# Token sums moved between matrix products, weight splits moved past query splits and V copies, in an 8-core decoder step

## The chip, the cores and the metric

The kernel runs on the 8 cores of one Trainium2 chip, every core with a program of the same shape on its own tokens. The metric is the device time of one execution, which is that of the slowest core, in microseconds (us). It was 1205.28 us (median of three executions, 1205.21 to 1206.91).

Each core has a matrix engine (PE; its weight loads are listed apart as PEld), a vector engine (DVE), a scalar engine (ACT), a general engine (POOL) and a queue for loads (SP). Each engine works through its own instructions in the order in which they are written; semaphores tie the engines together.

## What is computed

One inference step of a two-layer decoder. Layer 0 has RMS norm, one input projection for a retention mixer and a gated linear recurrence, an output projection and a SwiGLU feed-forward block. Layer 1 has RMS norm, query, key and value projections, an RMS norm per head, dilated window attention and again an output projection and a feed-forward block. Cut to what matters here:

```
def rmsnorm(x, g):
    return x * rsqrt(mean(x * x, -1) + EPS) * g          # layer 0's norm: the token sums of squares

q, k, v = split(rmsnorm(x) @ w_in, 3)                      # layer 1
q = head_rms(q, qg); k = head_rms(k, kg)                   # norm per head of 64
o = combine(dilated_band(q, k, v, d, w // d) for w, d in PATTERNS)     # prompt
os = combine(dilated_gather(qs, cache + k, cache + v, ...))            # samples
```

All is float32. A product of two float32 operands is made of three products of rounded halves: each operand is split into a high half (a rounded copy, made by ACT) and a low half (the difference, made by DVE).

## The kernel before, in words

**Weights.** The weights are 192 units of 128 x 1024. For each, SP loads 512 KB into a raw buffer (`load_unit`), ACT writes the high half (`feed_hi`, the copy on L329) and DVE the low half (`feed_lo`, the subtraction on L335). Raw buffers and pairs of halves are slots in a ring: a load waits for the low half of the slot's last unit, a high half for the products of the slot's last unit. Where `feed_hi` and `feed_lo` stand among the other instructions of ACT and DVE is written out by hand.

**Layer 0, its norm (stage 1).** ACT squares the inputs and DVE adds them into `NA.acc`. PE runs `first_tiles`: two tiles of products (j = 0, 1), eight steps k each; after the last step of tile 0 it runs `sums`: four passes with a matrix of ones that put the sums over features into banks 6 and 7, one narrow product for the eight sample tokens (L701), and nine token sums (L704: a 128 x 128 block of `acc` is the stationary operand, one column of ones the moving one). Then come the last nine products of tile 1, then `token_tile` 0, 1, 2 and so on. DVE turns the sums into means (L939 for banks 6 and 7, L941 to L944 for the rest), ACT takes roots, DVE refines them (`newton`) and scales the first tile with them (`lru_x(0)`, whose last instruction is L559; it raises `x_out`). Token tiles 0 and 1 overwrite banks 6 and 7 and wait for `n_rm`; token tile 2 overwrites a bank of tile 0 and waits for `x_out` 1.

**Layer 1, keys and queries (stage 5).** There are eight key tiles (n = 0 to 7, 600 columns) and eight query tiles (n = 8 to 15, 184 columns). For each, PE makes the products, two steps into the next tile it adds `sums` of the squares per head (L1641). ACT: `root(n-1)`, `square(n)`, `high(n-1)` (the high half of the normed tile), then `feed_hi` of the unit four ahead. DVE: `mean(n-1)` (L1775), `feed_lo`, `normed(n-1)` (three instructions of `newton`, then L1794), then `decode_columns(n-1)`: the sample tokens' columns copied to `KN8` (one copy, L1803) or `QB` (two copies, L1807).

**Layer 1, values and the start of the attention (stages 5 and 6).** Twenty value tiles (four groups g of five tiles t) follow. ACT copies each out of PSUM (`values`, L1754, semaphore `e_v`), and at t = 4 of each group first runs `feed_hi` of one unit; DVE runs `feed_lo` of it. After tile 18 ACT runs the exponential of the sample scores (L1764). Then the attention takes pairs v = 0 to 15: PE `scores(v)` (L1927), DVE `biased(2v)` and `biased(2v+1)` (L2091, the scores plus a row block of 206 KB of bias, semaphore `a_red`), ACT `probs`, PE `turn` (L1938). `scores(0)` waits for all twenty V copies, `scores(v)` for `a_red` 2v, so for both `biased` of the pair before. Sample steps stand between: step ("t", i) (L1969) is run in pairs 1, 2 and 3.

**POOL's queue.** POOL issues the loads of the bias blocks into six buffers (L2322). Ahead of block 3 it issues the four stores of the new values (`v_new`, 600 KB each, L2317), each after a wait for the V copies of its group (`e_v` 5, 10, 15, 20). Buffers 3 to 5 lie over operands of the value tiles, so their loads must come after `e_v` 20; blocks 6 and later wait for their buffer's last `biased`.

Of the kernel before, what the change touches and what calls it, by code (L numbers as in the profile page):

```python
# [27 lines left out]
NSM = 8  # L28
# [216 lines left out]
def build(nc, a):  # L245
# [284 lines left out]
    cs_in, q_rb, rb_at = sem("causal_in"), sem("q_decay_scaled"), sem("r_gathered")  # L530
    t_sum, t_rm, t_root, t_nw, t_kd = (sem("tok_a_" + x) for x in ("sums", "mean", "root", "newton", "decay_scaled"))
# [149 lines left out]
    def s1_pe(pe):  # L681
# [12 lines left out]
        def sums():  # L694
            acc = NA.acc
            pe.wait_ge(c_in, 16 * N_CONST)
            pe.wait_ge(n_add, 7)
            for bank, c0 in ((6, 0), (7, 512)):
                mm = pe.matmul(PS[:, bank, 0:512], ones, acc[:, c0:c0 + 512], start=True, stop=True)
            mm.then_inc(n_sum, 1)  # L700
            pe.matmul(PS[:, 2, TCH:TCH + NSM], ones, acc[:, SEQ:TA], start=False, stop=True, skip_group_check=True)  # L701
            for t in range(KT + 1):
                rows = P if t < KT else NSM
                mm = pe.matmul(PS[0:rows, 2, TCH + NSM + t:TCH + NSM + t + 1], acc[:, t * P:t * P + rows], ones[:, 0:1],  # L704
                               start=False, stop=True, skip_group_check=True)
# [210 lines left out]
    def s1_dve(dve):  # L916
# [21 lines left out]
        for bank, c0 in ((6, 0), (7, 512)):  # L938
            dve.tensor_scalar(NA.rm[:, c0:c0 + 512], PS[:, bank, 0:512], 1.0 / D, EPS, ALU.mult, ALU.add)  # L939
# [774 lines left out]
    def s5_act(act):  # L1714
# [19 lines left out]

        for n in range(2 * KT):
# [5 lines left out]
            if n:  # L1741
                high(n - 1)
            feed_hi(act, ahead(U_K1 + n))

        def values(n):
# [3 lines left out]
            if t == NT5 - 1:  # L1749
# [9 lines left out]
        high(2 * KT - 1)  # L1759
        for n in range(1, 4 * NT5):  # L1760
# [6 lines left out]
    def s5_dve(dve):  # L1767
# [29 lines left out]
        def decode_columns(n):  # L1797
            m = e_tile(n)[4]
            if n == 0:
                dve.wait_ge(m_z, 6)  # L1800
            dve.wait_ge(e_kn, n + 1)
            if n < KT:
                op = dve.tensor_copy(KN8[:, m, :], KN[n % 2][:, 0:NSM])  # L1803
            else:
                for e in range(2):
                    c = 2 * NSM * (m % 2) + e * NSM
                    op = dve.tensor_copy(QB[e * DH:(e + 1) * DH, m, c:c + NSM], KN[n % 2][e * DH:(e + 1) * DH, 0:NSM])  # L1807
            op.then_inc(e_q8, 1)

        for n in range(2 * KT):  # L1810
            if n == 1:
                norm_eps()
            if n:
# [3 lines left out]
                decode_columns(n - 1)  # L1817
# [5 lines left out]
        decode_columns(2 * KT - 1)  # L1823
        for n in range(4 * NT5):
# [3 lines left out]
            if t == NT5 - 1:  # L1828
# [51 lines left out]
    SMP = {1: [("t", 0)], 2: [("t", 1)], 3: [("t", 2)], 4: [("v", 0), ("v", 1)], 6: [("v", 2), ("v", 3)],  # L1880
# [194 lines left out]
    def s6_dve(dve):  # L2075
# [31 lines left out]
        feed_lo(dve, U_OUT1 + 2)  # L2107
# [4 lines left out]
        for v in range(LAST):  # L2112
# [7 lines left out]
            if v < N_PAIR:  # L2120
                biased(2 * v + 1)
            if 1 <= v <= N_PAIR:
# [66 lines left out]
    with ctx:  # L2189
# [82 lines left out]
        def _(pool):  # L2272
# [39 lines left out]
            for n in range(NU_):  # L2312
                if n == 3:
                    for g in range(4):
# [122 lines left out]
```

## Time and profile before

| | before |
|---|---|
| median of three executions | 1205.28 us |
| the profiled execution | 1207.1 us |
| its span, first to last instruction, slowest core (2) | 1205.3 us |
| spans of cores 0 to 7 | 1205.3, 1196.3, 1205.3, 1196.7, 1197.5, 1203.6, 1200.3, 1197.7 us |
| busy on core 2: PE / DVE / ACT / POOL | 1159.2 / 666.8 / 473.4 / 84.7 us |
| chain that ended last: PE / DVE / ACT / DMA | 83 / 10 / 4 / 2 % of the span |

The profiled execution took 1.8 us more than its span. The profile lists, for one core, each instruction with its line, engine and operands; what ended an engine's idle time is inferred from the semaphores. Times are counted from the span's start.

### The profile page before, as it was taken

The numbers are of one execution on the slowest core, as the hardware profiler recorded it, in microseconds if no ns is written. First come the engines' busy times: TensorE is split into PE (matmuls) and PEld (weight loads), VectorE is DVE, ScalarE is ACT, GpSimd is POOL, SyncE is SP. The second block draws the span as 40 slices with busy tenths as digits, with TensorE's granted clock in tenths as the row PEclk, the third lists the DMA queues.
The fourth block names the chain that finished last, engine by engine and source line by source line (L and its number), as shares of the span: only waits on it lengthen the run. The fifth ranks groups of instructions, "written<-read, shape, count | busy, mean of one in ns | idle before, by whom it ended". The sixth has DMA issues, their size and how long they took to land.

```text
span 1205.3 us, 19995 instructions; the slowest of 8 cores (1196.3 to 1205.3 us)
## 1 busy us (share of the span) xinstructions
PE 1159.2 (96%) x8502; PEld 1105.6 (92%) x8502; DVE 666.8 (55%) x1049; ACT 473.4 (39%) x729; POOL 84.7 (7%) x110
## 2 busy tenths in 40 slices
PE   5999999899999999999999999999999898899998
PEld 5999999668999999999999999999888787889998
DVE  5875377556465444422444444446751354898873
ACT  6554544322342222211222223333432476666751
POOL 0000010100000000000000000012210121013300
PEclk9999999899999999999999999999899899889999
DMA  9311152500333222232222232223356575657781
GB/s 276 100 36 36 36 172 71 153 1 1 114 105 88 71 88 77 81 88 73 83 74 88 70 88 88 71 71 99 106 178 204 175 202 150 230 202 239 238 251 38
DMA packets 38840, 138.94 MB, mean 115 GB/s; under 512 B 5080, under 2 KB 6648, under 8 KB 37984
## 3 DMA queue, kind: packets, MB, share of 16 engines
q1 hardware_dynamic: 34448, 119.31, 32.0%
q0 software_dynamic: 4304, 18.36, 5.2%
q8 instruction: 67, 1.10, 0.4%
q14 instruction: 21, 0.17, 0.0%
HBM read 131.70 MB, written 5.95 MB: 114 GB/s over the span
## 4 chain that ended last, share of the span: by engine, by line
PE 83%; DVE 10%; ACT 4%; DMA 2%; issue 1%; SPq 0%; ACTq 0%; DVEq 0%
PE psum L358 33%; PE psum L1360 12%; PE psum L392 11%; PE psum L369 8%; PE psum L371 3%; DVE w_lo L335 3%; PE psum L1050 3%; PE psum L717 2%; ACT w_hi L329 1%; PE psum L1036 1%; PE psum L691 1%; PE psum L1255 1%; PE psum L1927 1%; PE psum L1938 1%; PE psum L1688 1%
## 5 line engine op out<-in xcount | busy, mean ns | idle before, releaser
L335 DVE TENSOR_TENSOR w_lo<-w_raw,w_hi 128x1024 fp32r<-128x1024 f32 x192 | 235.2, 1227 | 153.2 <-ACT w_hi L329 151.0
L329 ACT ACTIVATE w_hi<-w_raw 128x1024 fp32r<-128x1024 f32 x192 | 201.1, 1051 | 118.4 <-PE psum L1360 79.4
L358 PE MATMUL psum<-f_hi,w_hi 128*128 128x300 f32 (+1 forms) x896 | 205.4, 305 | 2.1 <-DVE qk_normed L1794 2.1
L358 PE MATMUL psum<-f_hi,w_lo 128*128 128x300 f32 (+1 forms) x896 | 200.8, 299 | 0.0
L358 PE MATMUL psum<-f_lo,w_hi 128*128 128x300 f32 (+1 forms) x896 | 199.7, 298 | 0.0
L358 PEld LDWEIGHTS psum<-f_hi,w_hi 128*128 128x128 f32 x896 | 149.5, 190 | 5.0 <-DVE qk_normed L1794 3.9
L358 PEld LDWEIGHTS psum<-f_lo,w_hi 128*128 128x128 f32 x896 | 149.3, 190 | 0.1
L358 PEld LDWEIGHTS psum<-f_hi,w_lo 128*128 128x128 f32 x896 | 148.5, 190 | 0.0
L369 PE MATMUL psum<-h_queries,w_hi 128*128 128x368 f32 x304 | 88.5, 367 | 2.7 <-DVE h_queries L1455 2.7
L1360 PE MATMUL psum<-ffn_hi,w_hi 128*128 128x300 f32 x352 | 77.3, 301 | 0.0
L1360 PE MATMUL psum<-ffn_hi,w_lo 128*128 128x300 f32 x352 | 77.0, 300 | 0.0
L371 PE MATMUL psum<-h_queries,w_lo 128*128 128x184 f32 x304 | 76.1, 250 | 0.0
L1380 ACT ACTIVATE ffn_hi<-ffn_u 128x600 fp32r<-128x600 f32 x22 | 15.5, 706 | 124.0 <-DVE ffn_u L1412 124.0
L392 PE MATMUL psum<-w_hi,h_all_hi 128*128 128x256 f32 (+1 forms) x216 | 62.9, 291 | 0.0
L369 PEld LDWEIGHTS psum<-h_queries,w_hi 128*128 128x128 f32 x304 | 58.7, 193 | 3.3 <-DVE h_queries L1455 3.3
L392 PE MATMUL psum<-w_hi,h_all_lo 128*128 128x256 f32 (+1 forms) x216 | 60.5, 280 | 0.0
L392 PE MATMUL psum<-w_lo,h_all_hi 128*128 128x256 f32 (+1 forms) x216 | 60.3, 279 | 0.0
L371 PEld LDWEIGHTS psum<-h_queries,w_lo 128*128 128x128 f32 x304 | 59.8, 197 | 0.0
L358 PE MATMUL psum<-h_hi,w_hi 128*128 128x300 f32 x256 | 57.6, 306 | 0.6 <-issue 0.6
L1360 PEld LDWEIGHTS psum<-ffn_hi,w_lo 128*128 128x128 f32 x352 | 57.4, 188 | 0.0
L1360 PEld LDWEIGHTS psum<-ffn_hi,w_hi 128*128 128x128 f32 x352 | 57.4, 188 | 0.0
L358 PE MATMUL psum<-h_hi,w_lo 128*128 128x300 f32 x256 | 56.1, 300 | 0.0
(330 smaller groups left out, 2220.6 us busy)
## 6 DMA issues: line engine op xcount, KB each, us to landing
w_raw<-weights SPq DMA_DIRECT2D x192, 512.0 KB, 4.2
att_bias<-c_bias POOLq DMA_DIRECT2D x32, 206.2 KB, 6.8
smp_kt<-cache_kt SPq DMA_DIRECT2D x8, 640.0 KB, 5.0
smp_v<-cache_v SPq DMA_DIRECT2D x20, 256.0 KB, 6.1
x_all<-x_all SPq DMA_DIRECT2D x3, 1032.0 KB, 16.3
x_need<-x_need SPq DMA_DIRECT2D x1, 2400.0 KB, 22.5
causal<-c_causal POOLq DMA_DIRECT2D x1, 2400.0 KB, 15.1
x_res<-x_need POOLq DMA_DIRECT2D x1, 2400.0 KB, 12.2
```

Of the source, the lines that this page charges most:

```text
L329: act.activation(WHS[WS_[i]][:, :], RAWS[RS_[i]][:, :], ACT.Copy).then_inc(w_hi, 1)
L335: dve.tensor_tensor(WLS[WS_[i]][:, :], RAWS[RS_[i]][:, :], WHS[WS_[i]][:, :].bitcast(F32), ALU.subtract).then_inc(w_lo, 1)
L358: mm = pe.matmul(PS[:, bank, 0:w], st[s][:, k * P:(k + 1) * P], mv[:, k, c0:c0 + w], start=(n == 0 and x == 0), stop=(n == KT - 1 and x == 2))
L369: pe.matmul(PS[:, bank, 0:2 * CQ], WHS[s][:, c:c + P], both[:, k, :], start=(n == 0), stop=False, skip_group_check=True)
L371: mm = pe.matmul(PS[:, bank, 0:CQ_WIDE], WLS[s][:, c:c + P], both[:, k, 0:CQ_WIDE], start=False, stop=(n == len(blocks) - 1), skip_group_c ...
L392: mm = pe.matmul(out, st[:, k, c0:c0 + n], mv[WS_[u]][:, c:c + 2 * P], start=(k == 0 and x == 0), stop=(k == KT - 1 and x == 2))
L691: pe.matmul(PS[:, 6 + y, 0:LCH], WG[:, y, j, :], XC[:, c * LCH:(c + 1) * LCH], start=True, stop=True).then_inc(g_in, 1)
L717: mm = pe.matmul(PS[:, 3 * j + c, 0:TCH], st[s][:, k * P:(k + 1) * P], mv[:, k, c * TCH:(c + 1) * TCH], start=(k == 0 and x == 0), stop=(k ...
L1036: mm = pe.matmul(PS[:, 2 * e + x, c0 - off:c1 - off], KTT[par(h), g, j * P:(j + 1) * P], QP[par(h), g, c0:c1], start=True, stop=True)
L1050: mm = pe.matmul(PS[:, b + x, c0 - off:c1 - off], VR[:, j, h * DV:(h + 1) * DV], ATTP[s % 2][:, e, c0:c1], start=(j == 0), stop=(j == KT - ...
L1360: mm = pe.matmul(PS[:, bank, 0:n], st[sl][:, c:c + P], mv[:, c0:c0 + n], start=(f == 0 and i == 0), stop=(f == per - 1 and i == 2))
L1380: act.activation(GH[:, f, :], UU[i % 2][:, :], ACT.Copy).then_inc(f_hi, 1)
```

## The change

Five edits, one program:

1. Stage 1: the nine token sums leave `sums` and are put behind each of the nine products of tile 1's last step. Token tiles 0 and 1 wait for a new semaphore `n_bk`, raised when DVE has read banks 6 and 7, in place of `n_rm`.
2. Stage 5: `decode_columns` moves from DVE to ACT, behind `high`. For the query tiles from n = 9 on ACT runs `feed_hi` ahead of `high` and `decode_columns`.
3. End of stage 5: the last `feed_hi` (and `feed_lo`) leaves the place ahead of the last V copy; both remaining units are split later, on ACT between the last V copy and `probs(0)`, on DVE behind `biased(1)` and `biased(3)`.
4. Sample steps ("t", 0..2) run in pairs 0, 1, 2.
5. POOL: ahead of bias block 3 there is one wait for `e_v` 20, then the first three V stores, then blocks 3 to 5; the fourth store goes ahead of block 6.

```diff
-            for t in range(KT + 1):
-                rows = P if t < KT else NSM
-                mm = pe.matmul(PS[0:rows, 2, TCH + NSM + t:...], acc[:, t * P:t * P + rows], ones[:, 0:1], ...)
-            mm.then_inc(t_sum, 1)
+        def token_sum(t):
+            ...
+            if t == KT:
+                mm.then_inc(t_sum, 1)
...
+                            if k == KT - 1 and j == 1:
+                                token_sum(3 * x + c)
...
             if n < 2:
-                pe.wait_ge(n_rm, 1)
+                pe.wait_ge(n_bk, 1)
...
+        op.then_inc(n_bk, 1)
         dve.wait_ge(t_sum, 1)
...
             square(n)
-            if n:
+            if n > KT:
+                feed_hi(act, ahead(U_K1 + n))
                 high(n - 1)
-            feed_hi(act, ahead(U_K1 + n))
+                decode_columns(n - 1)
+            else:
+                if n:
+                    high(n - 1)
+                    decode_columns(n - 1)
+                feed_hi(act, ahead(U_K1 + n))
...
-            if t == NT5 - 1:
+            if t == NT5 - 1 and g < 3:
                 feed_hi(act, U_V1 + 2 * g + 3)
...
-                decode_columns(n - 1)
...
-            if t == NT5 - 1:
+            if t == NT5 - 1 and g < 3:
                 feed_lo(dve, U_V1 + 2 * g + 3)
...
-    SMP = {1: [("t", 0)], 2: [("t", 1)], 3: [("t", 2)], 4: ...
+    SMP = {0: [("t", 0)], 1: [("t", 1)], 2: [("t", 2)], 4: ...
...
-        feed_lo(dve, U_OUT1 + 2)
         dve.wait_ge(b_p, 1)
...
                 biased(2 * v + 1)
+            if v < 2:
+                feed_lo(dve, U_OUT1 + 1 + v)
...
             for n in range(NU_):
                 if n == 3:
-                    for g in range(4):
+                    pool.wait_ge(e_v, 4 * NT5)
+                if n == 3 or n == N_AB:
+                    for g in range(3) if n == 3 else (3,):
                         c = slice(2 * P * g, 2 * P * (g + 1))
                         pool.wait_ge(e_v, (g + 1) * NT5)
                         pool.dma_start(a["v_new"]...
```

## Rows read from the trace of the kernel before

**Rows 1.** Timeline of PE, stage 1: start, length (us), line, operation, count.

```profile
38.48 2.05 PE L704 MATMUL psum<-mats,norm_a 128*128 128x1 f32 x18
40.46 0.74 PE L717 MATMUL psum<-h_all_hi,w_hi 128*128 128x344 f32 x3
...
41.99 0.28 PE L392 MATMUL psum<-w_hi,h_all_hi 128*128 128x256 f32 x1
...
47.66 0.28 PE L392 MATMUL psum<-w_hi,h_all_hi 128*128 128x256 f32 x1
```

**Rows 2.** Timeline of DVE, stage 1; brackets: idle time before, and its releaser.

```profile
40.56 0.17 DVE L941 TENSOR_SCALAR norm_a<-psum 128x8 f32<-128x8 f32 x1 [0.23 <-PE psum L704]
...
47.27 0.16 DVE L559 TENSOR_TENSOR lru_x<-psum,norm_a 128x8 f32<-128x8 f32 x1
```

**Rows 3.** Timeline of PE, stage 2: narrow passes between wider ones.

```profile
265.53 0.28 PE L1053 MATMUL psum<-ret_att,ret_v 128*128 128x8 f32 x2
...
265.89 1.24 PE L1050 MATMUL psum<-ret_atts,ret_v 128*128 128x416 f32 x4
```

**Rows 4.** Timeline of DVE, stage 5, key tiles.

```profile
806.53 0.78 DVE L1775 SCALAR_TENSOR_TENSOR qk_mean<-psum,qk_eps 128x600 f32<-128x600 f32 x1 [2.28 <-PE psum L1641]
```

**Rows 5.** Timeline of DVE, stage 5, one query tile.

```profile
868.98 0.35 DVE L1775 SCALAR_TENSOR_TENSOR qk_mean<-psum,qk_eps 128x184 f32<-128x184 f32 x1
869.95 1.23 DVE L335 TENSOR_TENSOR w_lo<-w_raw,w_hi 128x1024 fp32r<-128x1024 f32 x1 [0.61 <-ACT w_hi L329]
...
872.68 0.35 DVE L1807 COPY smp_q_blocks<-qk_normed 64x8 f32<-64x8 f32 x2
```

**Rows 6.** Timeline of ACT, stage 5, the same query tile.

```profile
868.61 0.36 ACT L1733 ACTIVATE att_q_hi<-qk_normed 128x184 fp32r<-128x184 f32 x1 [1.70 <-DVE qk_normed L1794]
```

**Rows 7.** Timeline of PE, stage 5, the longest wait among the query tiles.

```profile
861.78 0.98 PE L1641 MATMUL psum<-qk_sq,mats 128*128 128x184 f32 x2 [1.23 <-ACT qk_sq L1719]
```

**Rows 8.** Chain that ended last, end of the query tiles: start, length, what.

```profile
883.21 1.98 PE psum L358 x18
```

**Rows 9.** Windows: stretch, length, busy per engine, granted clock, DMA; core 2.

```profile
862.00:868.00 6.00, 6.00 (x28) 6.00 (x29) 5.14 (x12) 1.87 (x4) 0.58 (x1) 0.50 0.31 91
959.00:961.00 2.00, 1.83 (x13) 1.47 (x14) 0.12 (x2) 1.12 (x4) 0.75 (x2) 0.50 0.93 272
```

**Rows 10.** Windows, core 5, the same place among its query tiles.

```profile
862.18:864.18 2.00, 2.00 (x20) 2.00 (x19) 1.85 (x7) 0.20 (x1) 0.00 (x0) 1.00 0.51 55
```

**Rows 11.** Page, part 6, DMA issues: KB each, median us to landing.

```profile
w_raw<-weights SPq DMA_DIRECT2D x192, 512.0 KB, 4.2
```

**Rows 12.** Timeline of ACT, start of stage 6.

```profile
953.72 1.04 ACT L329 ACTIVATE w_hi<-w_raw 128x1024 fp32r<-128x1024 f32 x1
954.66 0.45 ACT L1754 ACTIVATE att_v<-psum,tok_r 120x256 f32<-120x256 f32 x1
```

**Rows 13.** Timeline of PE, start of stage 6: first products of pairs 0, 1, 2.

```profile
955.17 0.51 PE L1927 MATMUL psum<-att_k_hi,att_q_hi 64*88 64x300 f32 x4 [1.82 <-ACT att_v L1754]
...
959.17 0.80 PE L1927 MATMUL psum<-att_k_hi,att_q_hi 64*88 64x300 f32 x4 [2.93 <-DVE att_min L2091]
...
964.20 0.51 PE L1927 MATMUL psum<-att_k_hi,att_q_hi 64*88 64x300 f32 x4
```

**Rows 14.** Timeline of DVE, start of stage 6: `biased(3)`.

```profile
962.25 0.78 DVE L2091 CUSTOM_DVE_ANT_0 att_scores<-psum,att_bias 88x600 f32<-88x600 f32 x1 [0.45 <-DMA att_bias<-c_bias]
```

**Rows 15.** Timeline of POOL's issues: third and fourth V store, bias blocks 3 to 5.

```profile
937.10 0.90 POOL L2317 DMA_DIRECT2D out_v_new<-att_v  x1 [17.42 <-ACT att_v L1754]
955.42 0.90 POOL L2317 DMA_DIRECT2D out_v_new<-att_v  x1 [17.42 <-ACT att_v L1754]
956.31 1.61 POOL L2322 DMA_DIRECT2D att_bias<-c_bias  x3
```

**Rows 16.** DMA issues of two stretches (901 to 903, 966.0 to 966.8 us), us to landing.

```profile
out_v_new<-att_v POOLq DMA_DIRECT2D x1, 600.0 KB, 4.8
att_bias<-c_bias POOLq DMA_DIRECT2D x1, 206.2 KB, 2.9
```

More of the change, by code:

```diff
@@ L530, in build @@
     cs_in, q_rb, rb_at = sem("causal_in"), sem("q_decay_scaled"), sem("r_gathered")
+    n_bk = sem("sum_banks_read")
     t_sum, t_rm, t_root, t_nw, t_kd = (sem("tok_a_" + x) for x in ("sums", "mean", "root", "newton", "decay_scaled"))
@@ L701, in sums @@
             pe.matmul(PS[:, 2, TCH:TCH + NSM], ones, acc[:, SEQ:TA], start=False, stop=True, skip_group_check=True)
-            for t in range(KT + 1):
-                rows = P if t < KT else NSM
-                mm = pe.matmul(PS[0:rows, 2, TCH + NSM + t:TCH + NSM + t + 1], acc[:, t * P:t * P + rows], ones[:, 0:1],
-                               start=False, stop=True, skip_group_check=True)
-            mm.then_inc(t_sum, 1)
+        def token_sum(t):
+            rows = P if t < KT else NSM
+            mm = pe.matmul(PS[0:rows, 2, TCH + NSM + t:TCH + NSM + t + 1], NA.acc[:, t * P:t * P + rows], ones[:, 0:1],
+                           start=False, stop=True, skip_group_check=True)
+            if t == KT:
+                mm.then_inc(t_sum, 1)
         def first_tiles():
@@ L938, in s1_dve @@
         for bank, c0 in ((6, 0), (7, 512)):
-            dve.tensor_scalar(NA.rm[:, c0:c0 + 512], PS[:, bank, 0:512], 1.0 / D, EPS, ALU.mult, ALU.add)
+            op = dve.tensor_scalar(NA.rm[:, c0:c0 + 512], PS[:, bank, 0:512], 1.0 / D, EPS, ALU.mult, ALU.add)
+        op.then_inc(n_bk, 1)
         dve.wait_ge(t_sum, 1)
@@ L1733, in high, with decode_columns @@
             act.activation(hi[:, m, 0:w], KN[n % 2][:, 0:w], ACT.Copy).then_inc(e_hi, 1)
+        def decode_columns(n):
+            m = e_tile(n)[4]
+            if n == 0:
+                act.wait_ge(m_z, 6)
+            act.wait_ge(e_kn, n + 1)
+            if n < KT:
+                op = act.activation(KN8[:, m, :], KN[n % 2][:, 0:NSM], ACT.Copy)
+            else:
+                for e in range(2):
+                    c = 2 * NSM * (m % 2) + e * NSM
+                    op = act.activation(QB[e * DH:(e + 1) * DH, m, c:c + NSM], KN[n % 2][e * DH:(e + 1) * DH, 0:NSM],
+                                        ACT.Copy)
+            op.then_inc(e_q8, 1)
         for n in range(2 * KT):
@@ L1740, in s5_act @@
             square(n)
-            if n:
+            if n > KT:
+                feed_hi(act, ahead(U_K1 + n))
                 high(n - 1)
-            feed_hi(act, ahead(U_K1 + n))
+                decode_columns(n - 1)
+            else:
+                if n:
+                    high(n - 1)
+                    decode_columns(n - 1)
+                feed_hi(act, ahead(U_K1 + n))
         def values(n):
@@ L1759, in s5_act @@
         high(2 * KT - 1)
+        decode_columns(2 * KT - 1)
         for n in range(1, 4 * NT5):
@@ L1795, in normed @@
                                      e_view(n, ER[:, :]), ALU.mult, ALU.mult).then_inc(e_kn, 1)
[L1797 to L1808, printed above, removed]
         for n in range(2 * KT):
@@ L1822, in s5_dve @@
         normed(2 * KT - 1)
-        decode_columns(2 * KT - 1)
         for n in range(4 * NT5):
@@ L1878, in build @@
     LAST = N_PAIR + 3
-    SMP = {1: [("t", 0)], 2: [("t", 1)], 3: [("t", 2)], 4: [("v", 0), ("v", 1)], 6: [("v", 2), ("v", 3)],
+    SMP = {0: [("t", 0)], 1: [("t", 1)], 2: [("t", 2)], 4: [("v", 0), ("v", 1)], 6: [("v", 2), ("v", 3)],
            8: [("v", 4), ("v", 5)], 10: [("v", 6), ("v", 7)], 12: [("v", 8), ("v", 9), ("c", 0)], 14: [("f", 0)]}
```

## Prediction, made before the change was run

> **What bounds the kernel now.** I read the span of each core first, then the chain of work that ended last, then PE's, ACT's, DVE's and POOL's timelines at the four places that the change touches. PE carries 83% of the chain, so an edit counts only where PE waits, or where PE itself works less. The reader is to see three such places. In stage 1 PE never waits: it runs the nine token sums alone, from 38.48 to 40.46 us, then the last nine products of tile 1, then token tile 0 at 41.99 and token tile 2 at 47.66 [rows 1]. Token tile 2 needs `x_out`, which L559 raises at 47.43 [rows 2], so it has 0.2 us to spare. Among the query tiles PE waits, because DVE waits for ACT's weight half, and ACT writes that half behind `high`, which waits for DVE's `normed` [rows 5, 6]: a ring. At the start of the attention PE waits 1.82 us for the last V copy and 2.93 us for the first `biased` pair [rows 13].
>
> **Stage 1.** The price of a token sum between products isn't in this stage; two ends bound it. In today's block it costs 2.05 / 9 = 0.23 us [rows 1]. It could also vanish beside the product (0). The nearest row is stage 2: four passes of 8 columns between wider ones take 265.89 - 265.53 = 0.36 us, 0.09 a pass [rows 3]; a token sum is two passes, 0.18 us. I take that, as it is the same mixture. PE then needs 38.48 + 1.53 (nine products, 41.99 - 40.46) + 9 x 0.18 = 41.63 us: 0.36 us gained. But the last token sum now ends at 41.63 instead of 40.46. Everything behind L941 on DVE is in series (means, root on ACT, `newton`, `lru_x`), so L941 and with it L559 move 1.17 us, to 48.6. `n_bk` frees tiles 0 and 1 early, but they hadn't waited; they end at 47.66 - 0.36 = 47.30, and token tile 2 then waits 1.3 us and starts at 48.65: **+1.0 us**. Ends: at price 0 the sums end at 40.0, L559 at 47.0, -0.6 us; at 0.23, +1.4. PE runs on without a wait from there for 100 us, so the sum passes on.
>
> The Trainium skill ("TensorE: Matmul & The Clock Gate", section "Step-by-step: what each phase is for") says that PE pulls weight loads ahead, so that the next weights load while the present product runs. By that rule alone the sums would hide and this stage would gain 0.6 us; the stage 2 row, where narrow passes still took 0.09 us each, speaks against it.
>
> **Key and query tiles.** For key tiles DVE idles 2.28 us behind its copy until PE's sums [rows 4], and ACT idles too: moving one copy changes nothing. At n = 8 ACT keeps the old order with the copy ahead of the weight half, so PE's wait at 861.78 [rows 7] ends about 0.2 us later (about what DVE's copies cost each, 0.35 / 2 [rows 5]). From n = 9 on the ring is cut. DVE's own work for a tile is 872.68 - 868.98 - 0.61 = 3.09 us [rows 5] against a period of 4.07 today (0.61 idle and 0.38 of copies on top). PE's is less: 24 products at 1.98 / 18 = 0.11 [rows 8], and 0.2 for the sums, 2.9 us. So PE or DVE sets the pace now. Core 2's clock is at its lower level (0.50, 1.2 GHz) for 6 us after that wait [rows 9], which will stay. From 861.98 PE has 138 products and six sums to the first value tile: 15.3 + 1.3 us, plus 3.2 for 6.4 us at half speed, so 881.8. Today it gets there at 883.21 + 1.98 = 885.19 [rows 8]: **-3.4 us**. On a core whose clock holds, as core 5's [rows 10], DVE sets the pace and the gain is about 4.7. The first unit fed behind the wait for a load is the third value unit: its raw buffer frees at about 876, the load takes 4.2 us [rows 11], so ACT stands on it for some 2 us, with the splits of query 13 and the root of 14 queued behind. PE's value tile 2 needs the latter by about 887 and has it by 885: no cost.
>
> **Start of the attention.** The last V copy moves from 954.66 to 953.72 [rows 12], so `e_v` reaches 20 about 0.95 us earlier, and `scores(0)` with it. `biased(0)` and `biased(1)` no longer stand behind two weight halves; `scores(1)` can start at about 956.9, 2.3 us early, with sample step ("t", 0) in the gap. Then DVE comes to `biased(3)`, and here is the term that decides. Today block 3 of the bias is already late: DVE waited for it until 962.25 [rows 14], with one V store ahead of it on POOL's queue; the other three had been issued long before, the third at 937.10 [rows 15]. The new wait for `e_v` 20 stands ahead of all of them, so three stores of 600 KB precede block 3, not one. What a store adds: 600 KB at the 272 GB/s of that stretch [rows 9] is 2.3 us; by the landings of a lone store and a lone block (4.8 and 2.9 us for 600 and 206 KB [rows 16]) 2.9 us. I take 2.6 for each. POOL's own issue, 0.9 us a store [rows 15], hides behind that. Block 3 lands at 962.25 - 0.95 + 5.2 = 966.5. Queued behind `biased(3)` on DVE are the second weight split and pair 2; on ACT `probs(3)` and the copies of the turned probabilities. `scores(2)` needs `biased(3)` (0.75 us): 967.3 against 964.20 [rows 13], +3.1. One sample step (0.9 us) is out of the way by then: -0.9. But PE will have idled some 7 us. After the 2.93 us today it ran at 1.2 GHz from 959.17 to about 964 [rows 9, 13], so the same follows from 967.3, where today the clock is back: 5 us at half speed, +2.5. Sum **+4.7 us** (ends: 2.3 and 2.9 a store, clock loss 1.7 to 3.2: +3.3 to +6.0). Block 6 stands behind the fourth store and lands near 972, about when it is needed. The later wait for sample values counts from PE's first sample step and shifts along.
>
> **Sum.** 1.0 - 3.4 + 4.7 = +2.3 us on a span of 1205.3: 1207.6. The profiled execution took 1207.1 us, so it would take 1209.4; the median of the runs stood at 1205.28, so I forecast **1207.6** for the median.
>
> **Rivals.**
> - *The clock falls in stage 1* (slower). The wait of 1.3 us before token tile 2 is as long as the 1.23 us after which core 2 lost its clock [rows 7, 9] and core 5 did not [rows 10]. At 1.2 GHz for 5 to 6 us it costs 2.5 to 3 us more, in a stretch that PE alone bounds: about +5, 1210. It decides from one slow core on, as the slowest counts. For it: both slowest cores (0 and 2) dropped before. Against it: PE is full right up to the wait.
> - *Block 3 comes in time* (faster). If the bias isn't held by the stores, `biased(3)` follows `biased(2)` at 959 and `scores(2)` starts at about 959.8, with the sample step done: -4.4 - 0.9, and no idle for the clock to fall. Sum 1.0 - 3.4 - 5.3 = -7.7, about 1198. It decides where the extra stores together cost under 1 us. Against it: block 3 waits today behind a single store. The Trainium skill ("DMA: Bandwidth & Descriptors", section "Queues, rings and completion order") says that a later data descriptor may finish its write before an earlier one; by that alone 1198 would be possible, while today's wait for block 3 speaks for a queue.
> - *The token sums hide*: stage 1 gives -0.6, the sum is +0.7, 1206. By [rows 3] unlikely.
> - *The query ring isn't cut*, as high halves turn out to wait for loads there: then the -3.4 is missing and the time is near 1211; the loads take 4.2 us [rows 11] against some 9 us that three tiles give. I count it with the clock's case.
>
> **How the numbers follow.** Chances: forecast 0.38, clock (and ring) 0.24, block 3 in time 0.24, token sums hidden 0.14. About 0.2%, 2.4 us, is what a measurement here tells from no change. The forecast's own range, +0.7 to +4.5, lies half inside that: 0.19 same, 0.19 slower. The hidden sums are all same. So faster 0.24, same 0.33, slower 0.43. The forecast's own range is 1206.0 to 1209.8; with the clock's case and the centre of the fast one, 1198 to 1211, about 0.15 is left out.
>
> **What would show it.** In the profile of the changed kernel: L704's passes between L717's, a gap of PE near 47.3 ended by L559, and token tile 2 near 48.6 (before 47 and no gap: the sums hide). Query periods of DVE near 3.1 us, no wait for ACT's weight half, the first value tile 3 to 5 us earlier. At the start of the attention DVE's wait for a bias load grows from 0.45 us to about 8, and three V stores stand ahead of the blocks; if there is no such wait, the step of the stores is wrong and the time falls under 1200. A granted clock of 0.50 near 48 us would show the first rival.

## The result and the profile after

| | before | after |
|---|---|---|
| median of 41 executions each | 1205.93 us | 1208.93 us |
| ratio, 95% interval | | 1.002, 1.0013 to 1.0026 |
| the profiled execution, and its span | 1207.1, 1205.3 us (core 2) | 1208.2, 1206.4 us (core 3) |
| spans of cores 0 to 7 after | | 1206.3, 1199.6, 1201.0, 1206.4, 1196.8, 1203.2, 1204.2, 1205.2 us |

Medians are of all executions, while ratios leave out those in which the cores of one half of the chip, or of both, ran over 1% longer at a lower granted clock.

The changed kernel is slower by 0.13 to 0.26%, or 1.6 to 3.1 us. The forecast was +2.3 us, 1207.6 with a range of 1206.0 to 1209.8. The sum came out; several of its terms did not, and they cancelled.

The slowest core is a poor ruler for single terms: the cores of one kernel, all with the same program, reach the key tiles' first sums anywhere from 790.0 to 797.2 us before, and from 790.4 to 797.9 us after. So I cut each core's span at instructions that both kernels have, and take means over the eight cores:

| stretch (mean of 8 cores, us) | before | after | difference |
|---|---|---|---|
| first norm sums of stage 1 to token tile 2 | 12.00 | 12.37 | +0.37 |
| start to the key tiles' first sums (holds the row above) | 794.19 | 794.40 | +0.21 |
| key tiles' first sums to the first value tile | 87.85 | 84.82 | -3.03 |
| first value tile to `scores(0)` | 70.14 | 69.19 | -0.95 |
| `scores(0)` to `scores(4)` | 16.56 | 23.18 | +6.62 |
| of it, `scores(0)` to `scores(2)` | 9.01 | 14.05 | +5.04 |
| `scores(4)` to the end | 231.59 | 231.25 | -0.34 |
| span | 1200.34 | 1202.84 | +2.50 |

**Stage 1.** Timeline of PE, core 3 after (start, length in us; brackets: idle time before, and its releaser), against [rows 1]:

```profile
38.61 0.40 PE L720 MATMUL psum<-h_all_hi,w_hi 128*128 128x344 f32 x1
38.85 0.28 PE L706 MATMUL psum<-mats,norm_a 128*128 128x1 f32 x2
38.99 0.40 PE L720 MATMUL psum<-h_all_hi,w_hi 128*128 128x344 f32 x1
...
41.98 0.20 PE L706 MATMUL psum<-mats,norm_a 128*8 128x1 f32 x2
42.10 0.39 PE L392 MATMUL psum<-w_hi,h_all_hi 128*128 128x256 f32 x1
...
49.12 0.39 PE L392 MATMUL psum<-w_hi,h_all_hi 128*128 128x256 f32 x1 [1.07 <-DVE lru_x L560]
```

Products and token sums alternate every 0.38 us. A product alone took 0.17 (1.53 / 9), so a token sum costs 0.21 between products. In the block nine of them took 1.98 from the first one's start to the next product's, 0.22 each (the 0.23 of the prediction takes the row's whole length): hardly anything is hidden. DVE, same core, against [rows 2]:

```profile
42.21 0.17 DVE L947 TENSOR_SCALAR norm_a<-psum 128x8 f32<-128x8 f32 x1 [1.75 <-PE psum L706]
...
48.91 0.15 DVE L560 TENSOR_TENSOR lru_x<-psum,norm_a 128x8 f32<-128x8 f32 x1
```

As forecast, the last sum carries L560 along, and token tile 2 waits for it, 1.07 us on every core. From the start of the sums to token tile 2 it is 10.51 us (49.12 - 38.61) against 9.18 (47.66 - 38.48): +1.33 us. The mean over the cores moved only 0.37, and that is because of the kernel before. Windows of its core 1 (stretch, length, busy time of PE, PEld, DVE, ACT, POOL, granted clock, DMA share, GB/s):

```profile
38.00:39.00 1.00, 1.00 (x9) 0.96 (x9) 0.49 (x5) 0.33 (x2) 0.00 (x0) 0.98 0.95 266
39.00:40.00 1.00, 1.00 (x5) 1.00 (x5) 0.75 (x5) 0.83 (x1) 0.00 (x0) 0.50 0.56 225
40.00:42.00 2.00, 2.00 (x11) 2.00 (x10) 1.97 (x2) 1.06 (x1) 0.00 (x0) 0.50 0.00 0
42.00:43.00 1.00, 1.00 (x9) 1.00 (x9) 0.96 (x2) 0.00 (x0) 0.00 (x0) 0.81 0.00 0
```

On five of its cores (1, 3, 5, 6, 7) the granted clock fell to 0.50 behind the block of token sums, and the stretch took 12.57 to 12.58 us; on cores 0, 2 and 4 it stayed at 1.00 and took 11.04. After, it takes 12.37 to 12.38 on all eight, at 1.00 throughout. So the edit costs 1.33 us on a core that had kept its clock and gives back 0.2 on one that had not. Whether the 0.37 reaches the key tiles these traces cannot tell: the way there from token tile 2 takes 745.8 to 747.7 us in the means of the fourteen kernels, which hardly differ on it.

**Query tiles.** DVE on core 3 after, one tile's period, against [rows 5]:

```profile
868.35 0.34 DVE L1802 SCALAR_TENSOR_TENSOR qk_mean<-psum,qk_eps 128x184 f32<-128x184 f32 x1
868.60 1.22 DVE L335 TENSOR_TENSOR w_lo<-w_raw,w_hi 128x1024 fp32r<-128x1024 f32 x1
869.74 0.73 DVE L461 TENSOR_TENSOR qk_t<-qk_r 128x184 f32<-128x184 f32 x1
...
871.59 0.34 DVE L1802 SCALAR_TENSOR_TENSOR qk_mean<-psum,qk_eps 128x184 f32<-128x184 f32 x1
```

POOL, the low half of the same tile, behind the high half on ACT:

```profile
868.90 1.36 POOL L1852 TENSOR_TENSOR att_q_lo<-qk_normed,att_q_hi 128x184 fp32r<-128x184 f32 x1 [1.89 <-ACT att_q_hi L1739]
```

The same subtraction in the kernel before, core 2, where it ran beside DVE's mean and the idle time behind that:

```profile
869.04 0.58 POOL L1840 TENSOR_TENSOR att_q_lo<-qk_normed,att_q_hi 128x184 fp32r<-128x184 f32 x1 [3.49 <-ACT att_q_hi L1733]
```

The idle 0.61 us and the copies are gone, but the period is 3.24 us, not 3.09. L461 takes 0.73 where it took 0.34, and POOL's subtraction 1.36 in place of 0.58. PE on the same core, against [rows 7]:

```profile
862.58 0.58 PE L1647 MATMUL psum<-qk_sq,mats 128*128 128x184 f32 x2 [1.33 <-ACT qk_sq L1725]
866.54 0.58 PE L1647 MATMUL psum<-qk_sq,mats 128*128 128x184 f32 x2 [0.74 <-ACT qk_sq L1725]
869.78 0.58 PE L1647 MATMUL psum<-qk_sq,mats 128*128 128x184 f32 x2
```

With its clock at 1.00, as here, PE follows DVE's period (866.54 to 869.78). Core 3, whose clock holds throughout, and cores 5 and 7, at 0.50 for 3.4 us behind this wait, take 84.0 to 84.1 us for the whole stretch; the other five, at 0.50 for 6.8 us, take 85.2 to 85.3.

**Start of the attention.** PE, core 3, first products of pairs 0, 1, 2, 3 and 4, against [rows 13]:

```profile
951.11 0.51 PE L1939 MATMUL psum<-att_k_hi,att_q_hi 64*88 64x300 f32 x4 [0.88 <-ACT att_v L1780]
...
953.74 0.51 PE L1939 MATMUL psum<-att_k_hi,att_q_hi 64*88 64x300 f32 x4 [0.48 <-DVE att_min L2103]
...
965.48 0.80 PE L1939 MATMUL psum<-att_k_hi,att_q_hi 64*88 64x300 f32 x4 [8.86 <-DVE att_min L2103]
...
970.31 0.79 PE L1939 MATMUL psum<-att_k_hi,att_q_hi 64*88 64x300 f32 x4
...
974.43 0.51 PE L1939 MATMUL psum<-att_k_hi,att_q_hi 64*88 64x300 f32 x4
```

DVE, `biased(2)` and `biased(3)`, against [rows 14], and POOL's issues, against [rows 15]:

```profile
954.83 0.78 DVE L2103 CUSTOM_DVE_ANT_0 att_scores<-psum,att_bias 88x600 f32<-88x600 f32 x1
...
964.64 0.78 DVE L2103 CUSTOM_DVE_ANT_0 att_scores<-psum,att_bias 88x600 f32<-88x600 f32 x1 [9.03 <-DMA att_bias<-c_bias]
```

```profile
951.35 2.76 POOL L2332 DMA_DIRECT2D out_v_new<-att_v  x3 [60.42 <-ACT att_v L1780]
954.10 1.63 POOL L2337 DMA_DIRECT2D att_bias<-c_bias  x3
955.73 0.94 POOL L2332 DMA_DIRECT2D out_v_new<-att_v  x1
```

The last V copy ends the wait of POOL's queue, which had stood for 60 us; three stores go out, then block 3, 10.4 us before DVE has it. On all eight cores DVE waits 7.66 to 9.48 us for it, and PE idles with it. Windows of core 3:

```profile
958.00:960.00 2.00, 0.00 (x0) 0.00 (x0) 0.00 (x0) 0.00 (x0) 0.22 (x1) 1.00 0.95 251
...
962.00:964.00 2.00, 0.00 (x0) 0.00 (x0) 0.00 (x0) 0.00 (x0) 0.00 (x0) 0.50 0.83 328
...
968.00:970.00 2.00, 2.00 (x13) 1.66 (x11) 0.88 (x5) 1.76 (x5) 1.04 (x2) 0.50 0.27 48
```

But for 0.22 us on POOL nothing computes from 958 to 964, the DMA engines are busy for 83 to 98% of it, and PE resumes at half clock. The chain that ended last holds the place in two pieces:

```profile
951.35 2.75 POOL out_v_new L2332 x3
954.10 10.40 DMA att_bias<-c_bias
```

### The profile page after: what moved, and what is told of

Read it like the earlier page. It is cut to its first block, busy times and chain, and to the rows that moved or that the text cites. A ratio compares the mean times of both kernels' runs of the same rounds, so it can differ in the third digit from the quotient of the medians.

```text
span 1206.4 us, 19996 instructions; the slowest of 8 cores (1196.8 to 1206.4 us)
## 1 busy us (share of the span) xinstructions
PE 1155.3 (96%) x8502; PEld 1100.7 (91%) x8502; DVE 663.4 (55%) x1025; ACT 476.9 (40%) x753; POOL 89.1 (7%) x110
## 4 chain that ended last, share of the span: by engine, by line
PE 82%; DVE 9%; DMA 4%; ACT 3%; issue 1%; POOL 0%; SPq 0%; ACTq 0%; DVEq 0%
PE psum L358 34%; PE psum L1366 12%; PE psum L392 10%; PE psum L369 8%; PE psum L371 3%; PE psum L1056 2%; DVE w_lo L335 2%; PE psum L720 2%; PE psum L1042 1%; DMA smp_v<-cache_v 1%; PE psum L692 1%; PE psum L1261 1%; PE psum L1647 1%; DMA att_bias<-c_bias 1%; PE psum L1939 1%
```

## The experiments

All ratios are against the kernel before on the same chip. The chips differ (medians of the kernel before of 1204.96 to 1212.34 us), so rows are compared by their ratios. "Value" is the stretch from the key tiles' first sums to the first value tile; "third" and "fifth" run from `scores(0)` to the first product of the third and fifth pair. Stretches are means of eight cores of one traced execution. Among e5, e6, e7, e9 and e12 the intervals of the ratios overlap: only the stretches tell these apart.

| kernel | median, us | ratio (95%) | value | third | fifth |
|---|---|---|---|---|---|
| after | 1208.93 | 1.0020 (1.0013 to 1.0026) | 84.82 | 14.05 | 23.18 |
| e1 early stores | 1198.36 | 0.9938 (0.9921 to 0.9954) | 84.48 | 5.61 | 12.81 |
| e2 before + POOL edit | 1213.33 | 1.0059 (1.0041 to 1.0076) | 87.84 | 14.53 | 24.13 |
| e3 before + query edit | 1202.78 | 0.9980 (0.9969 to 0.9992) | 84.48 | 8.99 | 16.62 |
| e4 before + stage 1 edit | 1207.49 | 1.0000 (0.9986 to 1.0014) | 87.84 | 9.04 | 16.64 |
| e5 e1 + block sums | 1196.98 | 0.9932 (0.9917 to 0.9947) | 84.35 | 5.45 | 12.44 |
| e6 e5 + POOL waits for L461 | 1196.97 | 0.9932 (0.9919 to 0.9946) | 84.22 | 5.45 | 12.50 |
| e7 e5 + half ahead from n = 8 | 1196.32 | 0.9926 (0.9912 to 0.9940) | 83.28 | 5.45 | 12.44 |
| e8 after, two stores ahead | 1204.71 | 0.9997 (0.9984 to 1.0010) | 84.35 | 11.65 | 20.76 |
| e9 e7 + POOL waits for newton | 1195.64 | 0.9918 (0.9900 to 0.9937) | 82.25 | 5.45 | 12.44 |
| e10 before + edits 3 and 4 | 1206.43 | 1.0010 (0.9999 to 1.0021) | 87.83 | 8.16 | 17.01 |
| e11 after, stores behind 3 to 5 | 1205.92 | 1.0004 (0.9987 to 1.0020) | 84.83 | 5.54 | 18.32 |
| e12 e9 + sums three by three | 1198.94 | 0.9909 (0.9886 to 0.9933) | 82.27 | 5.59 | 12.61 |

**e1: the stores issued as their groups are done.**

```diff
             for n in range(NU_):
-                if n == 3:
-                    pool.wait_ge(e_v, 4 * NT5)
                 if n == 3 or n == N_AB:
                     for g in range(3) if n == 3 else (3,):
                         ...
+                if n == 3:
+                    pool.wait_ge(e_v, 4 * NT5)
```

> The changed kernel with one wait moved: the first three V stores wait for their own groups again (e_v 5, 10, 15), so they are issued during the value tiles, and the wait for e_v 20 stands behind them, ahead of bias block 3. Nothing else differs from the changed kernel. Theory (the three stores on POOL's queue hold block 3): DVE's wait of 9.03 us for the bias at biased(3) falls under 1 us, scores(2) starts about 6 us after the last V copy instead of 14.9, no stretch of lower clock follows, and the time falls by 7 to 9 us against the changed kernel, to about 1200, 0.995 of the kernel before. Rival 1 (the block is late for another reason, its own load or the sample cache's loads): the wait stays at 5 us or more and the time stays near 1208. Rival 2 (the block comes in time, but the next late load, that of the sample values, takes its place): the wait is gone and the time falls by 3 us at most, to about 1205.

POOL and `biased(3)` on core 3 of e1:

```profile
933.52 0.90 POOL L2330 DMA_DIRECT2D out_v_new<-att_v  x1 [17.43 <-ACT att_v L1780]
950.89 1.63 POOL L2337 DMA_DIRECT2D att_bias<-c_bias  x3 [16.47 <-ACT att_v L1780]
```

```profile
955.37 0.78 DVE L2103 CUSTOM_DVE_ANT_0 att_scores<-psum,att_bias 88x600 f32<-88x600 f32 x1 [0.22 <-DMA att_bias<-c_bias]
```

The wait of `biased(3)` falls from 9.03 to 0.22 us here, to nothing on six cores and to 1.20 on core 2. `scores(0)` to `scores(4)` falls by 10.4 us: 8.4 up to the third pair and 1.9 behind it, where on seven cores no lower clock follows. That is more than the 7 to 9 expected; the ratio moves by 0.82%, 9.9 us. Rivals 1 and 2 fall. One wait moved turns a loss of 0.2% into a gain of 0.6%.

**e2: the POOL edit alone, on the kernel before.**

```diff
                 if n == 3:
-                    for g in range(4):
+                    pool.wait_ge(e_v, 4 * NT5)
+                if n == 3 or n == N_AB:
+                    for g in range(3) if n == 3 else (3,):
```

> The kernel before with the POOL edit alone (wait for e_v 20, three V stores, blocks 3 to 5, fourth store ahead of block 6). Theory (each store ahead of block 3 costs some 2.6 us, and there are two more of them): DVE's wait for block 3 grows from 0.45 us to about 6, scores(2) starts 4 to 6 us later, and the time is 1210 to 1212, 1.004 to 1.005 of the kernel before. Rival 1 (the stores don't hold the block): 1206, ratio 1.000. Rival 2 (the lost time is taken up by a later wait that was there anyway, the sample values'): the bias wait is there, and the ratio is under 1.002.

DVE waits 6.25 to 8.17 us for block 3, the third pair comes 5.5 us later (14.53 against 9.01), as expected, and the fifth 7.6 us later (24.13 against 16.56). So the two added stores cost 2.8 us each, and the slower way from the third to the fifth pair, with the clock at 0.50 on every core, 2.0 more. The ratio of 1.0059 is 7.1 us (4.9 to 9.2), above the 1.004 to 1.005 expected, though its interval reaches down to them. It shows no later wait that takes the loss up.

**e3: the query edit alone.** `decode_columns` on ACT and `feed_hi` ahead from n = 9, as in the change; nothing else.

> The kernel before with the query-tile edit alone (the sample tokens' copies on ACT, weight halves ahead of query halves from n = 9). Theory (the gain of the query tiles is real and reaches the end): from the first key sums to the first value tile 84.0 to 85.3 us on every core instead of 87.9 on the slowest, and the time falls by 2.6 to 3.8 us to about 1203, ratio 0.997 to 0.998. Rival 1 (the gain is given back at the start of the attention, which waits for loads that don't come earlier): the stretch is shorter but the ratio is 0.999 to 1.000. Rival 2 (the copies cost ACT what the order gains): the stretch stays at 87 us or more.

The stretch takes 84.0 to 85.3 us on every core and the time falls by 0.2%, 2.4 us (interval 1.0 to 3.7). The gain is real and reaches the end.

**e4: the stage 1 edit alone.** The token sums and `n_bk` as in the change; nothing else.

> The kernel before with the stage 1 edit alone (token sums between the products, n_bk). Theory (a token sum costs between products what it costs in a block, 0.22 us, and the last of them holds token tile 2): token tile 2 starts 1.3 us later than before, PE waits about 1.1 us for lru_x, the granted clock stays at 1.00, and the time grows by 1.0 to 1.4 us, ratio 1.001. Rival 1 (the clock falls after the new wait on some cores): +3 us or more, ratio 1.003. Rival 2 (the delay is taken up by a later wait before the end): ratio 1.000.

The ratio is 1.0000 with 1.7 us to either side: the time cannot tell. The traces can, for the stage itself. Token tile 2 waits 1.07 us on seven cores, and the stretch of stage 1 takes 12.37 to 12.38 us on them (12.65 on core 4, whose clock fell right behind the sums). I had expected +1.0 to +1.4 against a kernel before that I thought of as 11.04 everywhere; its mean is 12.00.

**e8: two stores ahead of block 3 instead of three.** The first store goes out early, the second and third behind the wait.

```diff
-                if n == 3:
-                    pool.wait_ge(e_v, 4 * NT5)
...
-                        pool.wait_ge(e_v, (g + 1) * NT5)
+                        pool.wait_ge(e_v, (g + 1) * NT5 if g < 1 else 4 * NT5)
```

> The changed kernel with the first V store issued early and two of them (the second and third) behind the wait for e_v 20, ahead of block 3. Theory (the queue: each store costs 2.6 us): from the last V copy's first pair of scores to the third pair's 5.5 us with no store ahead and 14.0 with three, so 11 to 11.5 with two, and the wait for block 3 is 5.5 to 6.5 us; time 1202 to 1206. Rival (it is the wait for e_v 20 itself or the burst, not the number of stores): 14 us as with three, and 1208.

The third pair comes at 11.65 us, just above the 11 to 11.5 expected, and not at 14. The wait is 5.42 to 7.45 us, and the ratio of 0.9997 says no change.

**e10: edits 3 and 4 alone.** The last weight split moves behind the last V copy, the sample steps run a pair earlier; POOL's order is that of before.

> The kernel before with edits 3 and 4 alone: the last weight split behind the last V copy, the sample steps one pair earlier; POOL's order is that of before, one V store ahead of block 3. Theory (a store ahead of the block costs 2.4 to 2.6 us wherever the V copy stands): from the first value tile to scores(0) 69.2 us in place of 70.14; from scores(0) to the third pair about 8 us (5.45 with no store ahead, 11.65 with two, 14.05 with three), and DVE waits 2 to 4 us for block 3; the lower clock follows on some cores. Time 1203 to 1204.5, ratio 0.998 to 0.999. Rival (block 3's own load, not the stores, sets when biased(3) can run): the third pair stands 5.5 us behind the first as with no store ahead, and the time is near 1201.

Core 6, `biased(3)`, the longest of eight waits (2.09 to 3.87 us):

```profile
962.40 0.78 DVE L2091 CUSTOM_DVE_ANT_0 att_scores<-psum,att_bias 88x600 f32<-88x600 f32 x1 [3.87 <-DMA att_bias<-c_bias]
```

`scores(0)` comes 0.94 us earlier, and the third pair 8.16 us behind it, as the theory says. But the time doesn't fall. PE now idles 1.9 to 3.7 us ahead of the third pair and on seven cores runs on at half clock, so that of the 0.94 us only 0.5 is left at the fifth pair (17.01 against 16.56 behind `scores(0)`). The ratio of 1.0010 (0.9999 to 1.0021) lies above the 0.998 to 0.999 expected: a miss by 2.4 us and more, of which the traces explain the lost 0.45 and not the rest.

With these kernels `scores(0)` to the third pair is a series: 5.61 us with no store ahead of block 3, 8.16 with one, 11.65 with two, 14.05 with three. From one to three that is 2.95 us a store in the mean, in unequal steps (3.49 and 2.40). The first one adds less, as the engines' own work takes 5.45 us to there without any wait for the bias (e5).

**e11: the same stores at the same time, behind blocks 3 to 5.**

```diff
-                if n == 3 or n == N_AB:
-                    for g in range(3) if n == 3 else (3,):
+                if n == N_AB:
+                    for g in range(4):
```

> The changed kernel with the same four V stores after the same wait for e_v 20, but all of them behind bias blocks 3 to 5 and ahead of block 6; the bytes of the stretch are the same, only the order on POOL's queue differs. Theory (what counts is how many stores stand ahead of a block on the queue): block 3 comes in time, scores(0) to the third pair takes 5.5 us as with early stores, and the wait moves to block 6, which now stands behind four stores (4 x 2.6 us): DVE waits some 5 to 7 us for it at biased(6), so that scores(0) to the fifth pair takes 18 to 21 us, and the time is 1204 to 1207. Rival (a burst of stores slows every load of its stretch, whatever the order): block 3 is late here too, and the third pair stands 12 to 14 us behind the first.

Core 7, POOL's issues and `biased(6)`:

```profile
949.08 1.54 POOL L2337 DMA_DIRECT2D att_bias<-c_bias  x3 [60.10 <-ACT att_v L1780]
950.61 3.66 POOL L2332 DMA_DIRECT2D out_v_new<-att_v  x4
954.27 2.13 POOL L2337 DMA_DIRECT2D att_bias<-c_bias  x4
```

```profile
965.44 0.78 DVE L2103 CUSTOM_DVE_ANT_0 att_scores<-psum,att_bias 88x600 f32<-88x600 f32 x1 [7.83 <-issue]
```

The bytes are the same, and block 3 comes in time: the third pair at 5.44 to 6.11 us. The wait has moved behind the four stores, to block 6 (the profile names no releaser for those 7.83 us, but the trace's landing marks put the last part of block 6 at 965.33). So it is the order on POOL's queue, not the burst as such, that holds a block.

**e5: e1 with the token sums back in one block** (`n_bk` kept).

> Early V stores (as in the run with the stores moved back to their groups) and, on top, the nine token sums back in one block inside sums; n_bk is kept. Theory (spreading the sums only moves the last of them later): token tile 2 has no wait for lru_x of more than 0.2 us and starts 1.3 us earlier; the time is 1.0 to 1.4 us under that of the early stores alone (1198.4), near 1197, ratio 0.993. Rival (the spread sums' delay is taken up elsewhere): the same time as with the early stores alone, ratio 0.994, though token tile 2 starts earlier.

PE no longer waits at token tile 2 on any core. But the two ratios, 0.9938 and 0.9932, have intervals that overlap, and in the trace the stage 1 stretch is 11.04 us on two cores and 12.56 to 12.58 on six, where the clock fell: 12.19 in the mean, 0.18 less than spread, where 1.3 was expected. A gain in time is not shown.

**e6: POOL's low half waits for the next tile's L461.**

```diff
             pool.wait_ge(e_hi, n + 1)
+            if KT <= n < 2 * KT - 1:
+                pool.wait_ge(e_nw, 3 * (n + 1) + 1)
             pool.tensor_tensor(lo[:, m, 0:w], ...)
```

> As the run with early stores and block sums, and POOL's low half of a query tile waits until DVE has done the first newton instruction (L461) of the next tile, so that it runs beside L464, L467 and normed instead of beside the weight split and L461. Theory (POOL's subtraction stands still while DVE's weight split runs, 1.36 us in place of 0.58, and then holds L461, 0.73 in place of 0.34): L461 falls to 0.34, POOL's subtraction to about 0.6, DVE's period on a core at full clock falls from 3.25 to the 2.99 that PE needs, the stretch from the first key sums to the first value tile falls by some 1.3 us there (84.0 to 82.7) and by at most 0.2 us on a core at the lower clock. Rival 1 (the two-operand instructions of DVE beside POOL all slow down): L464 or L467 grow by the same 0.38 and the period stays at 3.25. Rival 2 (L461 is long for another reason, waiting for ACT's root): L461 stays at 0.73. The time of the slowest core hardly moves in either case: 0 to 1 us.

Core 2 of e6, DVE and POOL:

```profile
861.95 0.34 DVE L461 TENSOR_TENSOR qk_t<-qk_r 128x184 f32<-128x184 f32 x1
...
862.72 0.61 DVE L467 SCALAR_TENSOR_TENSOR qk_r<-qk_t,qk_r 128x184 f32<-128x184 f32 x1
```

```profile
862.44 0.68 POOL L1850 TENSOR_TENSOR att_q_lo<-qk_normed,att_q_hi 128x184 fp32r<-128x184 f32 x1 [2.44 <-DVE qk_t L461]
```

L461 is back at 0.34, so rival 2 (a wait for ACT's root) falls, and POOL's is 0.68. Now L467 beside it has grown from 0.35 to 0.61: theory and rival 1 each get half. The collision is between POOL's subtraction and whichever DVE instruction with two such operands meets it: both here read SBUF alone. On the five cores whose clock stayed at 1.00, or fell for 3.4 us only, the stretch falls from 84.05 to between 83.55 and 83.69, not to the 82.7 expected.

**e7: the weight half ahead of the high half from n = 8 on.**

```diff
-            if n > KT:
+            if n >= KT:
                 feed_hi(act, ahead(U_K1 + n))
```

> As the run with early stores and block sums, and ACT feeds the weight half ahead of the high half from n = 8 on, not from n = 9. Theory (at n = 8 the half runs in ACT's idle time of 2.85 us, so that root(8) and square(9) come 1 us earlier): PE's wait of 1.32 us for the square at query tile 1 falls to about 0.3 us, the lower clock behind it doesn't come, and the stretch from the first key sums to the first value tile falls from 84.0 to 85.3 us to about 83 us on every core: 1 to 2.3 us, time near 1195.5. Rival (the half at n = 8 has to wait for its load or its buffer): ACT stands there, root(7) or square(8) of the key tile is not delayed but high(7) is, and the wait stays at 1.3 us or grows.

PE, core 2 of e7:

```profile
857.73 0.58 PE L1643 MATMUL psum<-qk_sq,mats 128*128 128x184 f32 x2 [0.38 <-ACT qk_sq L1721]
861.88 0.58 PE L1643 MATMUL psum<-qk_sq,mats 128*128 128x184 f32 x2 [0.92 <-ACT qk_sq L1721]
```

The wait of 1.32 us is down to 0.38, the next one is 0.92, and the stretch takes 83.25 to 83.32 us on all eight cores: no core lost its clock here. With e5 it had been 84.0 on six cores and 85.3 on two.

**e9: e7, and POOL's low half waits for all three newton instructions** (`3 * (n + 1) + 3` in the line of e6).

> Early V stores, block sums, the weight half ahead from n = 8 on, and POOL's low half of a query tile waiting until DVE has done all three newton instructions of the next tile, so that it runs beside normed and the mean, which read PSUM, and not beside L461, L464 or L467. Theory (POOL and DVE stand in each other's way only while DVE's instruction works from SBUF alone; in the kernel before, where it ran beside the sample copies and the mean, POOL's took 0.58 us): L461, L464 and L467 all at 0.34 to 0.35, POOL's subtraction at 0.58 to 0.7, DVE's period 2.9 and so PE's 2.99 sets the pace; the clock stays at 1.00; the stretch from the first key sums to the first value tile falls from 83.27 to about 82.2 us on every core, the time by 1 us to about 1195, ratio 0.991 to 0.992. Rival (any DVE instruction collides): normed or the mean grows and the stretch stays at 83.3 or more.

Core 2 of e9, POOL, then DVE:

```profile
865.12 0.58 POOL L1850 TENSOR_TENSOR att_q_lo<-qk_normed,att_q_hi 128x184 fp32r<-128x184 f32 x1 [3.99 <-DVE qk_r L467]
```

```profile
865.01 0.41 DVE L1817 SCALAR_TENSOR_TENSOR qk_normed<-psum,vectors,qk_r 128x184 f32<-128x184 f32 x1
865.34 0.34 DVE L1798 SCALAR_TENSOR_TENSOR qk_mean<-psum,qk_eps 128x184 f32<-128x184 f32 x1
...
868.20 0.34 DVE L1798 SCALAR_TENSOR_TENSOR qk_mean<-psum,qk_eps 128x184 f32<-128x184 f32 x1
```

Nobody is slowed: POOL takes 0.58, `normed` and the mean beside it are as long as before, the newton instructions take 0.34 and 0.35. DVE's period is 2.86 us, so PE's own, 2.99 (sums at 869.97 and 872.96), sets the pace. All eight cores take 82.2 to 82.3 us.

**e12: e9 with three token sums behind each of the first three products.**

```diff
-                            if k == KT - 1 and j == 1:
-                                token_sum(3 * x + c)
+                            if k == KT - 1 and j == 1 and x == 0:
+                                for t in range(3):
+                                    token_sum(3 * c + t)
```

> As the run with early stores, the weight half ahead from n = 8 and POOL's late low halves, and of stage 1 the token sums neither in one block nor one behind each product, but three behind each of the first three products of tile 1's last step. What the runs so far show of stage 1, counted from the first norm sums to token tile 2: 12.37 us where the sums are spread one by one, and with the block 11.04 on the cores whose granted clock stays at 1.00 and 12.57 on those where it falls to 0.50 behind the block. Theory (the last sum is what holds token tile 2, and products between the narrow passes keep the clock): the last sum ends six products of 0.17 us, 1.0 us, earlier than when spread one by one, the wait of 1.07 us for lru_x shrinks to 0.1 or less, and the stretch takes 11.3 to 11.4 us on all eight cores. Rival (the clock falls behind three sums in a row as behind nine): 12.4 to 12.6 us on some cores. The time: 0.5 to 1 us under that of the same kernel with the block (1195.64), which is below what the runs can tell.

PE, core 0 of e12:

```profile
37.88 0.40 PE L720 MATMUL psum<-h_all_hi,w_hi 128*128 128x344 f32 x1
38.12 0.72 PE L706 MATMUL psum<-mats,norm_a 128*128 128x1 f32 x6
```

The stage 1 stretch takes 11.32 to 11.45 us on all eight cores, against 11.04 or 12.57 with the block and 12.37 spread one by one. Token tile 2 waits 0.12 to 0.14 us, and no core's clock fell behind the sums. The ratio, 0.9909, is the lowest of all, though its interval holds e9's 0.9918.

## Why the prediction was right or wrong, point by point

**Stage 1, forecast +1.0: missed.** The mechanism on a core that keeps its clock was as told, with the price of a sum at 0.21 instead of 0.18: +1.33. The step that failed came before it: I read the stage on core 2 alone, where "PE never waits" and the clock holds. On five cores the block itself cost 1.5 us of clock, which the edit removes. The mean is +0.37. The rival *the clock falls in stage 1* had the sign reversed: it fell in the kernel before, not behind the new wait of 1.07 us. The Trainium skill's rule on weight loads ("TensorE: Matmul & The Clock Gate", section "Step-by-step: what each phase is for") that I set against the row does not show as a hidden sum here: a sum still costs 0.21 us between products.

**Query tiles, forecast -3.4, and -4.7 where the clock holds: mis-sized.** Measured: -2.6 and -3.8, -3.03 in the mean; e3 shows 2.4 us at the end. The ring was cut, the wait behind n = 8 ends 0.07 us later, counted from the first key sums (64.68 against 64.61; 0.2 forecast), the third value unit's load kept ACT waiting 0.75 us at no cost to PE. Two terms failed. "So PE or DVE sets the pace" at 2.9 and 3.09: on a core at full clock the pace was 3.24, as POOL's subtraction, no longer delayed past DVE's split, collided with it (e6, e9). Without the collision DVE's own work is 2.86 (e9) and not the 3.09 read from a tile with waits in it, so DVE would not have set the pace at all. And PE's own 2.9 is 2.99 (e9), so a tile's two sums cost 0.35 (2.99 - 24 x 0.11) rather than 0.2.

**Start of the attention, forecast +4.7 (3.3 to 6.0): right in mechanism, one term mis-sized.** Measured -0.95 + 6.62 = +5.67. `scores(0)` came 0.95 us earlier, as told. The third pair came +4.1 (5.04 - 0.95) where +3.1 was told: a store costs 2.95 us, not 2.6 (e10 to after), 0.7 us for two. The other 0.3 is the slack between `biased(3)` and `scores(2)` before: 1.2 us on core 2, which I had read, 0.9 in the mean. Clock loss less the sample step was +1.6 forecast and +1.57 measured (9.13 against 7.56 from third to fifth pair). That agreement is luck: against e5's 6.99, at full clock and with the step moved, the clock cost 2.1 and not 2.5, and the step was worth 0.6 and not 0.9. Block 6 cost nothing, as told: DVE waits for PE there.

**The rival *block 3 comes in time*** was priced at 1198. e1 makes it true and measured a ratio of 0.9938, 1197.8 of 1205.3. In the change it was not true: e11 shows that order decides. The rule that I set beside it, of the Trainium skill ("DMA: Bandwidth & Descriptors", section "Queues, rings and completion order"), that a later data descriptor may finish its write before an earlier one, did not free block 3: on all eight cores DVE waited for it. I had quoted half of that rule: by its other half a semaphore's increment lands only after every earlier write of the same DMA engine, and DVE waits for block 3 by a semaphore. The 7.66 to 9.48 us of waiting agree with that half.

**The sum.** +2.3 forecast against +2.5 in the mean of the cores and +1.6 to +3.1 by the ratio. Stage 1 was 0.6 too dear, the query tiles 0.4 too good, the start 1.0 too cheap, and the rest of the span moved by -0.5 (the start's +0.21 less stage 1's +0.37, and the end's -0.34), which is no more than the same stretches scatter between kernels that hardly differ there. That the sum met was partly luck. The edits alone (0.00, -0.20, +0.59, +0.10%) add up to +0.49%, the change to +0.20%; the gap of 0.29 is about as large as the uncertainty of such a sum. The stretches show it better: e2 and e10 give 7.57 + 0.45 - 0.94 = 7.1 us, together they cost 5.67. The likely reason, which no run separates, is that the POOL edit and edits 3 and 4 share a wait: the sample step and the splits fill idle time that the late block makes.

## What to carry to other kernels

A queue that waits for a late event must have nothing in front of its urgent load but that load: work that is ready earlier belongs ahead of the wait, and each transfer between costs (here 2.95 us for 600 KB), plus the clock that the idle PE loses. Read a stage on all cores before you price an edit in it, as one core can have a clock that the others do not. When an engine is freed from a wait, look at who runs beside it then: its new place may collide with another engine's work.

## What was not expected of the hardware

**A block of narrow passes and the clock.** Behind 18 one-column passes in a row (2.05 us, PE never idle) the granted clock fell from 1.00 to 0.50, that is from 2.4 to 1.2 GHz, on 45 of 64 cores of the eight kernels that have the block (one traced execution each), and the stretch took 12.57 us there, 11.04 on the other 19. With a product between any two sums it fell on 4 of 40 cores of five kernels. With three sums behind each of three products it fell behind the sums on none of the eight cores of one kernel. PE was busy throughout the sums in all three.

**POOL and DVE.** POOL's subtraction, 0.58 us in the kernel before, took 1.36 beside DVE's weight split, and DVE's next instruction 0.73 in place of 0.34. Beside `normed` and the mean, which take one operand from PSUM, both were undisturbed (e9). The Trainium skill ("SBUF — State Buffer", section "Who interferes with whom") says that a DVE instruction with two SBUF inputs contends with a GpSimd instruction that reads SBUF, and that issue order decides who stands still. These runs agree: L461 and L467 have both inputs in SBUF and grew when POOL was there first, the mean and `normed` did not. I had not weighed it when I took DVE's work from a tile in which the two did not meet.
